# Hybrid SSD and sliding-window layer on 8 cores: norm statistics, skip product and the masked dt*A array moved to other places in the order

## The edit

Six things change. (1) In the first tile's mixer (and its decode block) the array `L`, the mask times dt*A for 8 heads, is made by eight ScalarE activations of 128x128 with a scale per partition, and no longer by one VectorE product of 128x1024. (2) The statistics of the first norm leave stage `oa` and become a stage `os` of the same slot, behind the mask product `MT`. (3) The norm itself, `ob`, is one slot later, with the ends of the tile regrouped: the norms of its last two blocks are left to the next tile's projections. (4) In `fa`, the decay weighting `xdte` is computed ahead of the skip product `xsD`. (5) Three `dn` items, not two, stand ahead of `dtb`. (6) VectorE's memsets at the start come before its wait for the constants.

```diff
-            steps = [("L", 0, None), ("sc", 0, 0), ("ya", 1, None), ("fa", 0, None), ("sc", 0, 1), ("bb", 1, None),
-                     ("oa", 2, None), ("seg", 0, None), ("st", 1, None), ("pv", 0, None), ("gn", 1, None),
-                     ("MT", 0, None), ("ob", 2, None), ("mt", 1, None)]
+            steps = [("L", 0, None), ("sc", 0, 0), ("ob", 3, None), ("ya", 1, None), ("fa", 0, None), ("sc", 0, 1),
+                     ("bb", 1, None), ("oa", 2, None), ("seg", 0, None), ("st", 1, None), ("pv", 0, None),
+                     ("gn", 1, None), ("MT", 0, None), ("os", 2, None), ("mt", 1, None)]
...
-            for k in range(len(blocks) + 2):
+            for k in range(len(blocks) + 3):
...
-            before_stage = {"dtb": 2, "ya": 1, "oa": 1, "pv": 1, "mt": 3}
+            before_stage = {"dtb": 3, "ya": 1, "oa": 1, "pv": 1, "mt": 3}
...
-                main = sum(ms[:-1], [])
+                main = sum(ms[:-2], [])
+                end = ms[-2] + ms[-1]
...
-                last, left = ([], ms[-1]) if t > 1 else (ms[-1][:1], ms[-1][1:])
+                last = [item for item in end if item[0] == "mt"]
+                left = [item for item in end if item[0] != "mt"]
...
 # PE, seg
-                    e.wait_ge(dve_L, no("L", t, i))
+                    e.wait_ge(*((dve_L, no("L", t, i) - 5) if t > 1 else (act_L, 8 * no("L", t, i))))
...
 # ScalarE
+                elif st == "L" and t < 2:
+
+                    e.wait_ge(dve_dtA, no("dta", 1))
+                    if gb:
+                        e.wait_ge(pe_seg, gb)
+                    for h in range(8):
+                        e.activation(out=L[:, h, :].bitcast(F32R), in_=tri_f, func=AF.Identity,
+                                     scale=dtA[:, ix(t, i), h:h + 1]).then_inc(act_L, 1)
...
 # VectorE
-            e.wait_ge(d_cf, 16)
-            e.tensor_scalar(out=mst_r, in0=cfc(MST, 128), scalar1=1.0, scalar2=None, op0=ALU.mult)
-            e.wait_ge(act_ab, 2)
-            e.tensor_scalar(out=Ab[:], in0=Ab[:], scalar1=-1.0, scalar2=None, op0=ALU.mult)
             e.memset(halo[:], 0.0)
...
             e.drain().then_inc(dve_init, 1)
+            e.wait_ge(d_cf, 16)
+            e.tensor_scalar(out=mst_r, in0=cfc(MST, 128), scalar1=1.0, scalar2=None, op0=ALU.mult)
+            e.wait_ge(act_ab, 2)
+            e.tensor_scalar(out=Ab[:], in0=Ab[:], scalar1=-1.0, scalar2=None, op0=ALU.mult)
+            e.drain()
...
-                elif st == "L":
+                elif st == "L" and t > 1:
...
                                     op=ALU.mult).then_inc(dve_xdt, 1)
-                    e.tensor_tensor(out=h3(xsD[par]), in0=h3(px),
-                                    in1=cfc(DSK, 8).unsqueeze(2).broadcast_to([128, 8, 64]), op=ALU.mult).then_inc(EV[("fa", t, i)][0], 1)
                     e.wait_ge(dve_xdt, gb + 1)
                     if gb > 1:
                         e.wait_ge(pe_st, gb - 1)
                     e.tensor_tensor(out=h3(xdte[par]), in0=h3(xdt[par][:]),
                                     in1=e_of(t, 2, i).unsqueeze(2).broadcast_to([128, 8, 64]),
                                     op=ALU.mult).then_inc(dve_xdte, 1)
+                    e.tensor_tensor(out=h3(xsD[par]), in0=h3(px),
+                                    in1=cfc(DSK, 8).unsqueeze(2).broadcast_to([128, 8, 64]), op=ALU.mult).then_inc(EV[("fa", t, i)][0], 1)
...
                                            op1=ALU.add).then_inc(EV[("oa", t, i)][0], 1)
+                elif st == "os":
+                    h = rows(t, i)
                     e.wait_ge(*EV[("oa", t, i)])
                     stats(h, ln1[ix(t, i)], dve_l1, l1n[0])
```

More of the change, by code:

```diff
@@ L234, in build @@
             "pe_dn", "pe_ini", "pe_gus", "pe_hts"))
-        act_ab, act_tap, act_silu, act_dt, act_edt, act_sb, act_sq, act_n1, act_n2, act_kvo = map(sem, (
-            "act_ab", "act_tap", "act_silu", "act_dt", "act_edt", "act_sb", "act_sq", "act_n1", "act_n2", "act_kvo"))
+        act_ab, act_tap, act_silu, act_dt, act_edt, act_sb, act_sq, act_n1, act_n2, act_kvo, act_L = map(sem, (
+            "act_ab", "act_tap", "act_silu", "act_dt", "act_edt", "act_sb", "act_sq", "act_n1", "act_n2", "act_kvo", "act_L"))
         dve_init, dve_kvh, dve_hal, dve_halo, dve_cv, dve_dt, dve_dtA, dve_cum, dve_L, dve_xdt, dve_xdte, dve_MT = map(
@@ L576, in pool_program @@
                                     op=ALU.pow).then_inc(pool_rms, 1)
-                elif st == "oa":
-                    e.wait_ge(dve_l1, 3 * no("oa", t, i))
+                elif st == "os":
+                    e.wait_ge(dve_l1, 3 * no("os", t, i))
                     rsqrt(ln1[ix(t, i)]["mv"][:, 1:2], ln1[ix(t, i)], pool_l1, l1n[0])
@@ L1049, in act_program @@
                     s = ln1[ix(t, i)]
-                    e.wait_ge(pool_l1, 3 * no("oa", t, i))
+                    e.wait_ge(pool_l1, 3 * no("os", t, i))
                     e.activation(out=rows(t, i)[:], in_=rows(t, i)[:], func=AF.Identity, bias=s["nmr"][:],
```

## The computation

```python
proj = x @ w_in                      # columns: z | x_ssm, B, C | dt | q | k | v
xbc = silu(causal_conv4(xbc))
dt = softplus(dt_raw + dt_bias); a = -exp(a_log)
# SSD in blocks: decay inside a block from the running sum of dt*a
cum = cumsum(dt * a)
decay = exp(where(causal, cum[l] - cum[s], -inf))
y = (C B^T * decay) @ (xs * dt)  +  (C @ S_prev) * exp(cum)
S = exp(cum_end) * S_prev + B^T @ (xs * dt * exp(cum_end - cum))   # decay weighting
y = y + d_skip * xs                                                # skip product
y = gated_rms_norm(y, z)
o = sink_attention(q, k, v)          # window 128, ALiBi, learned sinks
h = LN1(alpha * x + concat(y, o) @ w_out)
out = LN2(alpha * h + (silu(h @ w_gate) * (h @ w_up)) @ w_down)
```

## Where the time went without the edit

| | before |
|---|---|
| median of three runs | 1776.05 us |
| the profiled execution, its span | 1758.4 us, 1757.4 us |
| TensorE (PE) busy | 1571.3 us, 89% |
| VectorE (DVE) busy | 953.7 us, 54% |
| ScalarE (ACT) busy | 595.4 us, 34% |
| GpSimd (POOL) busy | 484.9 us, 28% |
| PE and DVE busy from 120 to 180 us | 41.1 us, 47.7 us |
| PE and DVE busy from 300 to 600 us | 282.3 us, 178.2 us |
| DMA busy share, each stretch from 0 to 220 us | 0.91 to 1.06 |

### One profiled run, no edit

How to read it: one execution, slowest core, us unless ns; L and a number is a source line. 1 busy time by engine, 2 the same in 40 slices (tenths; PEclk the granted TensorE clock), 3 DMA queues, 4 the chain that set the end, 5 groups by cost and what they waited for, 6 DMA issues and landing times.

```text
span 1757.4 us, 31882 instructions; the slowest of 8 cores (1751.9 to 1757.4 us)
## 1 busy us (share of the span) xinstructions
PE 1571.3 (89%) x10898; PEld 961.8 (55%) x11048; DVE 953.7 (54%) x1506; ACT 595.4 (34%) x937; POOL 484.9 (28%) x519
## 2 busy tenths in 40 slices
PE   3776789899998999999998999899999999887993
PEld 2443545577446754576446754566446754565463
DVE  2557246574656646575637546574638546573113
ACT  2434313333333343344234343334234333333101
POOL 1221032012910164013701082014600181014504
PEclk9868889999999999999999999999999999998997
DMA  9999978723564265624554244524562355322532
GB/s 192 188 156 171 124 173 192 173 67 124 182 175 117 70 192 156 174 67 145 180 189 98 99 169 157 159 92 140 173 203 74 109 165 168 105 96 90 169 122 81
DMA packets 68374, 249.41 MB, mean 142 GB/s; under 512 B 8310, under 2 KB 8566, under 8 KB 67484
## 3 DMA queue, kind: packets, MB, share of 16 engines
q1 hardware_dynamic: 54368, 193.71, 35.1%
q0 software_dynamic: 13552, 53.11, 16.9%
q10 hardware_dynamic: 300, 0.55, 0.1%
HBM read 257.49 MB, written 39.87 MB: 169 GB/s over the span
## 4 chain that ended last, share of the span: by engine, by line
PE 78%; DVE 8%; issue 6%; DMA 3%; ACT 3%; POOL 1%; DVEq 0%; ACTq 0%; POOLq 0%; SPq 0%
PE bank L854 34%; PE bank L886 14%; PE bank L683 9%; PE bank L824 7%; PE bank L670 3%; DMA sb_slot<-wscr 2%; DVE sb_l_st L1102 2%; PE bank L739 1%; DVE sb_hb L1303 1%; DMA sb_hT<-x 1%; PE bank L649 1%; PE bank L743 1%; DVE sb_F L1167 1%; PE bank L833 1%; PE bank L754 1%
## 5 line engine op out<-in xcount | busy, mean ns | idle before, releaser
L854 PE MATMUL bank<-sb_hT,sb_slot 128*128 128x512 bf16 x2756 | 606.1, 379 | 5.5 <-DVE sb_hT L1310 1.4
L854 PEld LDWEIGHTS bank<-sb_hT,sb_slot 128*128 128x128 bf16 x2816 | 274.7, 98 | 332.2 <-issue 3.0
L886 PE MATMUL bank<-sb_slot,sb_act 128*128 128x256 bf16 x2816 | 337.0, 275 | 6.9 <-DVE sb_act L1330 3.3
L886 PEld LDWEIGHTS bank<-sb_slot,sb_act 128*128 128x128 bf16 x2816 | 274.4, 99 | 53.6 <-issue 12.4
L1330 DVE TENSOR_TENSOR sb_act<-sb_sgf,bank 128x512 bf16<-128x512 f32 x176 | 118.6, 684 | 279.9 <-PE bank L854 271.0
L1068 ACT ACTIVATE sb_sgf<-bank 128x512 f32<-128x512 f32 x176 | 105.1, 597 | 405.6 <-PE bank L854 376.7
L1167 DVE SCALAR_TENSOR_TENSOR sb_F<-sb_pre,sb_cf,sb_F 128x512 f32<-128x512 bf16 x192 | 223.0, 1163 | 19.5 <-ACT sb_F L975 6.1
L683 PE MATMUL bank<-sb_xT,sb_slot 128*128 128x512 bf16 x743 | 177.9, 394 | 22.7 <-ACT sb_act L954 11.0
L504 POOL TENSOR_TENSOR sb_hb<-sb_hb,sb_cf 128x1024 f32<-128x1024 f32 x62 | 152.1, 2453 | 8.9
L502 POOL TENSOR_TENSOR sb_hb<-sb_hb,sb_cf 128x1024 f32<-128x1024 f32 x62 | 154.0, 2484 | 0.7
L683 PEld LDWEIGHTS bank<-sb_xT,sb_slot 128*128 128x128 bf16 x768 | 76.8, 101 | 111.9 <-issue 33.9
(11 more groups left out here) (212 smaller groups left out, 1769.9 us busy)
## 6 DMA issues: line engine op xcount, KB each, us to landing
sb_slot<-wscr SPq DMA_DIRECT2D x297, 512.0 KB, 4.5
sb_hb<-x SPq DMA_DIRECT2D x32, 512.0 KB, 9.0
y<-sb_hb POOLq DMA_DIRECT2D x32, 512.0 KB, 3.2
wscr<-wp POOLq DMA_DIRECT2D x30, 512.0 KB, 67.3
sb_slot<-wscr SPq DMA_DIRECT2D x32, 384.0 KB, 5.7
sb_hT<-x POOLq DMA_DIRECT2D x32, 256.0 KB, 9.4
sb_slot<-wp POOLq DMA_DIRECT2D x9, 512.0 KB, 21.3
wscr<-sb_slot SPq DMA_DIRECT2D x9, 512.0 KB, 9.3
```

The lines of the kernel that those rows point to most:

```text
L854: m = e.matmul(pt, sl[:, kc, cols(jj)], hT[:, kc, :], start=kc == 0, stop=kc == 7)
L886: m = e.matmul(pt[:, 0:256], act_b[:, f, cols(b)], w_, start=f == 0, stop=f == 21)
```

## Measured

Change in run time: -0.63%.

The kernel after takes 1756.87 us, the kernel before 1774.89 us (medians of 20 runs each); the ratio is 0.9937, with a 95% interval of 0.9909 to 0.9964: faster by 0.6%. It leaves out two runs of before and four of after, of 1786 us and more, in which cores of a die were held at a far lower clock. The times that are left do not form one group: of the 18 of the kernel before, 7 lie between 1756.6 and 1759.0 us and 11 between 1774.3 and 1779.6 us, while the 16 of the kernel after lie between 1752.3 and 1761.5 us. The two profiled executions, 1758.4 us before and 1756.7 us after, differ by 1.7 us only.

What follows compares the result with a forecast made beforehand. The prediction took TensorE, busy for 89% of the span, to set the end. Its terms, 3 + 6 + 7 - 5 = 11 us or 0.6%, went with a forecast of 1762 us, between 1742 and 1776 us.

Steps and rivals of the forecast that it cites:

- The serial loop of the first mixer: First mixer: without the statistics each block's loop is about 1.5 us shorter, in three blocks and at the end, about 6 us.
- moving L: First mixer: L on ScalarE gains nothing by itself but makes room for the statistics behind the mask product.
- The earlier memsets: Start of the kernel: they save nothing, since the next transposes wait for x.
- What is left of it: Projections behind the first mixer: they wait for weights from a full DMA system, so 3 us of about 6 us count.
- The waits of the later tiles that go: Later tiles: the transposes' wait for gn shrinks by perhaps 6 us, and the wait for dtA by 7 us.
- The third item of down products ahead of dtb: Later tiles: a third dn item fills most of the wait for dtA, 8.6 us there, and gains 7 us.
- The skip product: It comes 0.68 us later and releases the bank pair on which st waits once per tile: plus 5 us.
- its rival: The later skip product delays seg and st in every block; with ScalarE's activations about 1785 us; over 1% slower: 0.07.
- The rival of the forecast: First mixer: ScalarE's eight activations hold up score exponentials; with the later skip product about 1785 us; over 1% slower: 0.07.

## Review

### Why the prediction came out right, and where its steps were not

**The measured outcome and its main cause.** The forecast was 11 us or 0.6% faster; measured were 0.9937 of the time before (0.9909 to 0.9964). This agreement is largely luck. In the runs behind that ratio, 11 of the 18 times of the kernel before stood near 1775 us and 7 near 1757.5 us, those of the kernel after near 1756 us. In a second timing, on a chip where before stayed near 1758 us, the same kernel after took 1755.57 us against 1758.37 us, 0.9990 (0.9975 to 1.0005). So most of the 0.6% is a time of 1775 us that the kernel after does not show, and not a shorter path. In the two executions of before near that time whose cores are known, 1774.47 and 1778.17 us, one die ran at a mean clock of 0.950 to 0.955 (0.966 on the other) and some of its cores ended 18 to 21 us later than the other die. The kernel after had cores at 0.946 to 0.953 in 13 of the 16 runs in the ratio, and took 1753.7 to 1761.5 us in them. Why it pays so little for it was not settled.

Without that group the change is worth 1 to 3 us, because its later tiles give back what they gain. The stretch from the first gate products to the end of a core shows it free of the start (medians of the 8 cores; with the skip product put back, of the 4 whose clock was not held at 0.81; idle time and clock up to the last matrix product):

| kernel | from the first gate products to the end | TensorE idle in it | TensorE at 1.2 GHz in it |
|---|---|---|---|
| before | 1517.4 us | 71.9 us | 29.0 us |
| after | 1516.1 us | 68.0 us | 44.4 us |
| after, statistics put back | 1533.0 us | 81.8 us | 46.1 us |
| after, skip product put back | 1503.0 us | 59.1 us | 35.8 us |
| after, output norms spread | 1502.8 us | 61.6 us | 29.0 us |
| after, both of these two | 1492.4 us | 52.6 us | 25.6 us |

The parts that help are worth 25 us there (1517.4 to 1492.4 us). The later skip product and the output norms that the regrouping moved take 24 us of it back, where the forecast, which had 13 us of gain in the later tiles, charged 5 us. Two terms were too small, on opposite sides, and their errors nearly cancel. The forecast of 1762 us is not the sum of 11 us taken from 1776.05 us either, which gives 1765 us.

**The serial loop of the first mixer: right.** The forecast said that the first norm's statistics stand in the loop between VectorE and TensorE, and that the first mixer gets 6 us shorter without them. It went from 96.0 to 89.1 us. With the statistics alone put back it took 96.8 us, and with L alone put back on VectorE 91.9 us: L made room for the statistics, as forecast, and was worth 2.8 us of the mixer beside them. That moving L would gain nothing by itself was not tested. The earlier memsets saved 1 us of waits at most, as forecast: TensorE's two waits at the start were 14.0 and 8.3 us before and 9.1 and 12.2 us after.

**What is left of it: a term that was too large.** The forecast let the full DMA system take half of this gain and kept 3 us. In the runs nearly all of it is taken. On one chip, mixers of 96.8 us (statistics put back), 91.9 us (L back on VectorE) and 88.9 us (skip product put back) were followed by gate products at 234.9, 235.9 and 236.2 us (medians of the cores). The gate products wait for projections whose weights a DMA loads, and these loads did not come earlier with an earlier TensorE (in the kernel after the DMA engines were busy for 0.94 to 0.96 of the time from 180 to 230 us): on a core of the last of these runs the projections began 9.2 us earlier than on one of the first, and waited 13.4 us for weights where the other waited 5.3 us.

**The waits of the later tiles that go: right in kind, too small in price.** The forecast took 6 us from the wait for gn (the gated norm's output, which the mixer's last transposes read) and 7 us from that for dtA (dt*a, which the stage dtb reads) in the later tiles. The wait for gn went from 17.6 to 8.2 us over the span and is gone from the later tiles (7.5 us); that for dtA went from 12.8 to 5.0 us (8.6 us of it were theirs). That the statistics do the first is shown: put back alone, they bring the wait for gn to 27.7 us and the kernel to 1772.36 us, 1.0085 of before. In the new order they are thus worth some 17 us of the later tiles (1533.0 against 1516.1 us), more than twice the 7.5 us of this wait that the kernel before had there. The third item of down products ahead of dtb was not taken back alone, so its share is argued from the wait for dtA.

**The skip product: right in kind, too small in price; the term that failed most.** The forecast charged 5 us for its later release of a bank pair, on which st (the product that updates the state) waits. That wait grew by 6.9 us (10.9 to 17.8 us), still once per tile and not in every block as its rival had it; a wait of the attention product pv for the same instruction, 2.6 us in all, is new. With this order alone undone the kernel took 1743.58 us, 0.9930 of before against 0.9990 for the kernel after on another chip, and the stretch from the gate products on was 13 us shorter. Some 9 us of that is idle time; the other 4 us are shorter busy time, with 36 in place of 44 us at 1.2 GHz: a wait at st is 2.3 us long now, and behind one of them the granted clock was 0.58 over 4 us of solid work, where it stayed at 1.00 behind the 1.4 us of before.

**What the forecast did not see.** Moving the norm by one slot made the list of a tile's leftovers two items longer, and that pushed ScalarE's four output norms (the second norm, LN2, of an earlier tile), 4.64 us in one piece, straight ahead of the copies of hT (the transposed h; TensorE's transposes wait until ScalarE has copied a bank out). TensorE waits 2.6 us there in each of four tiles, where it waited 0.3 us. Bringing the output projection forward left that as it was (1756.71 us); spreading the norms took it away, gave 0.9933 of before and made the stretch from the gate products on 13 us shorter. The wait and the clock behind it, on core 4 before and then after (timeline; then busy times of PE, PEld, DVE, ACT, POOL, the granted clock, the DMA share and GB/s):

```profile
628.09 2.37 ACT L1079 ACTIVATE sb_hb<-sb_hb,sb_l_nmr,sb_l_rstd 128x1024 f32<-128x1024 f32 x2
...
632.32 2.37 ACT L1079 ACTIVATE sb_hb<-sb_hb,sb_l_nmr,sb_l_rstd 128x1024 f32<-128x1024 f32 x2
...
635.64 1.06 PE L833 MATMUL bank<-sb_cf,sb_hb 128*128 128x128 f32 x8 [0.30 <-ACT sb_hT L1055]
```

```profile
635.00:641.00 6.00, 5.70 (x37) 3.60 (x35) 3.31 (x5) 2.84 (x5) 5.24 (x4) 1.00 0.30 119
```

```profile
619.22 4.64 ACT L1089 ACTIVATE sb_hb<-sb_hb,sb_l_nmr,sb_l_rstd 128x1024 f32<-128x1024 f32 x4
...
624.80 1.09 PE L835 MATMUL bank<-sb_cf,sb_hb 128*128 128x128 f32 x4 [2.56 <-ACT sb_hT L1065]
625.68 4.50 PE L685 MATMUL bank<-sb_xT,sb_slot 128*128 128x512 bf16 x15
```

```profile
620.00:624.00 4.00, 2.24 (x45) 2.00 (x43) 3.30 (x5) 3.97 (x5) 3.34 (x3) 1.00 0.41 131
624.00:630.00 6.00, 5.20 (x19) 2.63 (x20) 2.21 (x2) 2.69 (x4) 5.24 (x4) 0.72 0.22 87
```

So the later tiles trade: per tile 1.2 us for gn and 1.0 us for dtA go (one tile on core 4, near 740 us), and 0.9 us at st and 2.3 us for hT come, with stretches at the lower clock behind many of them. The third to sixth tiles took 777.9 us before and 781.6 us after. With both give-backs undone they took 762.7 us, and the kernel 1738.08 us, 0.9861 of before (0.9829 to 0.9893): that is what the rest of the change is worth.

**ScalarE's activations.** The rival of the forecast, that they hold up the score exponentials, did not come: 386 ns for one and 2.44 us for the eight of a block found room. The Trainium skill, in the page "ScalarE: Activation LUTs", section "What ACT_TABLE_LOAD costs", gives 186 ns, 93 ns for a pointer operand and 0.833 ns per element, and an overlap of 93 ns between neighbours; by that page an estimate is 386 ns for one of these and 2.44 us for eight, and the trace agrees.

### What to carry to other kernels

A wait that is shortened on TensorE is kept only if what comes next is ready: here projections that began 9.2 us earlier waited 8.1 us longer for weights. When items are dealt out evenly from a list, a longer list moves all items behind the new ones; look at what now stands in one heap ahead of the busiest engine's next input. And price a wait of TensorE with the clock behind it: with two waits of 2.3 to 2.6 us per tile cut back to 1.4 and 0.3 us, from the first gate products on 15.4 us of idle time went, but the kernel got 23.7 us shorter there, about half as much again, while the time at 1.2 GHz fell from 44.4 to 25.6 us.

### What the hardware showed that was not expected

The granted clock has a third level beside 1.2 and 2.4 GHz here. In the profiled execution after, core 0 had 0.81 in parts of the first mixer and in the projections behind it, core 2 of the same die at the same time did not, and both stood at 1.00 afterwards under denser work. Core 0 was let go at 246.4 us, some 9 us after its gate products had begun. Two stretches of core 0 and then of core 2 (columns as above):

```profile
180.00:230.00 50.00, 45.83 (x297) 27.64 (x298) 14.35 (x27) 16.31 (x22) 4.94 (x10) 0.81 0.96 128
260.00:320.00 60.00, 59.58 (x494) 31.28 (x500) 33.67 (x44) 18.80 (x36) 14.03 (x12) 1.00 0.94 191
```

```profile
180.00:230.00 50.00, 35.75 (x249) 20.95 (x247) 12.71 (x19) 12.41 (x18) 7.64 (x8) 0.89 0.94 129
260.00:320.00 60.00, 60.00 (x489) 30.99 (x486) 32.17 (x43) 18.43 (x35) 13.68 (x11) 1.00 0.93 207
```

The 0.89 of core 2 is a mean over 2.4 and 1.2 GHz. In the run with the skip product put back, two cores of a die, 4 and 5, were held at 0.81 for 89 and 80 us near the end, among dense products; core 4:

```profile
1647.00:1736.00 89.00, 82.76 (x490) 53.10 (x490) 17.07 (x34) 6.14 (x10) 1.70 (x5) 0.81 0.27 89
```

The Trainium skill, in the page "TensorE: Matmul & The Clock Gate", section "Part 1: The HAM clock gate (the "warmup" mystery)", tells of a limiter that takes a whole die to 13/16 of the clock and holds it while dense products last. The level agrees (0.81), and in the last row it was held among dense products. That only two cores of a die were held at a time, and that core 0 was let go once the products had become dense, differs, and there these rows decide.

What a lower mean clock costs differs from core to core. The kernel after ended its two cores with this level, at a mean clock of 0.95, at 1754.7 and 1755.6 us, beside 1747.2 to 1754.6 us on the others. In the two executions of before at 1774.47 and 1778.17 us all four cores of a die had a mean clock of 0.950 to 0.955: three of these eight cores ended at 1773.4 to 1777.1 us, and five at 1755.8 to 1762.9 us. Whether those stood at 0.81 was not recorded, and what makes the difference is open.
